# Softmax factors on a diagonal: prompt attention of a hybrid decoder step on one Trainium2 core

## The chip, the cores and the metric

The kernel runs on one core of one Trainium2 chip (trn2). The metric is the device time of one execution in microseconds; the median of three runs before the change is 3559.17 us (3544.91 to 3563.92).

## The reference

One inference step of a 4-layer decoder trunk for 512 prompt tokens and 8 sample tokens, width 1024. Layers 0 and 3 mix tokens by sparse attention, layer 1 by gated DeltaNet, layer 2 by a gated recurrence; each is followed by a convolutional FFN. The change lies in the attention of the prompt tokens. For every head there are three branches, and their outputs are summed with gates that depend on the token:

```python
s = jnp.where(m, einsum(q, k), NEG)        # selection branch; the window branch likewise
p = jax.nn.softmax(s, axis=-1)
o = gates[0] * o_c + gates[1] * (p_s @ v_s) + gates[2] * (p_w @ v_w)
```

For a prompt of 512 tokens all blocks are selected and all keys lie within the window, so both branches are causal attention over at most 512 keys, 16 heads of width 64, with different keys and values. The factor of a query's row is its gate divided by its sum of exponentials.

## The kernel before, in words

`trunk_program` (L2640) runs the stages one after the other. `nsa_attend` (L2117) is the attention of layers 0 and 3, some 214 us each. Its work is cut into 32 units: query tile i (0 to 3, 128 tokens each, outer loop) and head row t (0 to 7, two heads each, the halves g2=0 and g2=1). A unit has two steps, s=2u for the selection branch and s=2u+1 for the window branch; a step attends to i+1 key tiles of 128. The document calls the two steps of a unit a pair.

A step passes through these functions, each on its engine:
- `scores(s)` on TensorE (L2217, L2223): queries by keys into PSUM, then the causal mask as a product. Waits until the exponentials of step s-2 have emptied the bank.
- `maxima(s)` on VectorE (L2446): negated maxima of both halves.
- `exps(s)` on ScalarE (L2365): exponentials into `prob`, four slots of steps, with the sums in `total`.
- `factors(u)` on VectorE (L2455, L2458, L2463): reciprocal of four sums, times the gates; then four scalings of `prob` in place, one per step and half, 128 x (i+1)*128 elements each. The semaphore `scaled` counts steps.
- `turn(s)` on TensorE (L2234): waits for `scaled`, and for each half transposes i+1 blocks of `prob` with the identity into one PSUM bank (4 or 5). A half waits until the copy of the step before has emptied its bank.
- `copy_t(s, g2)` (ScalarE L2374, and VectorE L2471 for the second half of odd steps): PSUM to `prob_t`.
- `values(u)` on TensorE (L2243, L2250): the compressed branch and both steps' values by `prob_t`, accumulated in PSUM bank 6.
- `place(u)` on ScalarE (L2380) and `rest(u)` on VectorE (L2477): the output as two parts that sum to it.

The order of work on every engine is written out by hand. In iteration s of its loop TensorE issues `scores(s)`, `turn(s-3)`, and in odd iterations `values` of the unit before. VectorE issues `maxima(s)`, and in even iterations also `factors` of the unit that ended with step s-1, `copy_t(s-3)` and `rest`. ScalarE issues its copies of step s-3, then `exps(s)`. Between these stand pieces of the sample tokens' attention, at iterations that `KEYS_AT`, `TURNS_AT`, `VALUES_AT` and `JOIN_AT` (L2109) give: blocks of matmuls on TensorE (L2278, L2313), a transpose at the join (L2321), and small work on the others. From iteration 55 on ScalarE and GpSimd also split the first three output weight tiles in two parts (L205 and L209). The output projection (L173) follows the last units.

In the DeltaNet stage, which the change does not touch, line 1074 issues plain f32 products of 128x128 and line 1079 transposes of the same shape, in bursts of four.

Of the kernel before, what the change touches and what calls it, by code (L numbers as in the profile page):

```python
# [24 lines left out]
ALU = mybir.AluOpType  # L25
AX = mybir.AxisListType.X

P = 128
# [2088 lines left out]
def nsa_attend(nc, d, o, g, v, j):  # L2117
# [9 lines left out]
    with ExitStack() as ctx:  # L2127
        sc = Scope(nc, ctx, f"nsat{j}")
# [3 lines left out]
        prob = sc.sb("prob", [P, 4, 2, 512])  # L2132
# [3 lines left out]
        nmax = sc.sb("nmax", [P, 4, 2])  # L2136
        total = sc.sb("total", [P, 2, 2, 2])
        factor = sc.sb("factor", [P, 2, 2, 2])
        s_max = sc.sb("s_max", [P, 2])
        s_total = sc.sb("s_total", [P, 2])  # L2140
        s_factor = sc.sb("s_factor", [P, 3, 2])
# [5 lines left out]
        ps = sc.ps("ps", [P, 8, 512])  # L2147
# [2 lines left out]
        maxed = sc.sem("maxed")  # L2150
        exped = sc.sem("exped")
        factored = sc.sem("factored")
        scaled = sc.sem("scaled")
        turned = sc.sem("turned")
        copied = [sc.sem(f"copied{g2}") for g2 in range(2)]
        valued = sc.sem("valued")
# [53 lines left out]
        def _(pe):  # L2210
# [15 lines left out]

            def turn(s):
                i, t = units[s // 2]
                pe.wait_ge(scaled, s + 1)
                for g2 in range(2):  # L2230
                    if s >= 1:
                        pe.wait_ge(copied[g2], s)
                    for kt in range(i + 1):
                        mm = pe.transpose(ps[:, 4 + g2, kt * P:(kt + 1) * P], prob[:, s % 4, g2, kt * P:(kt + 1) * P], g.ident)  # L2234
                    mm.then_inc(turned, 1)

            def values(u):
# [89 lines left out]
            for s in range(steps + LAG + 1):  # L2327
                if s < steps:
                    scores(s)
                if 0 <= s - LAG < steps:  # L2330
                    turn(s - LAG)
                if 2 <= s - LAG <= steps and (s - LAG) % 2 == 0:
                    values((s - LAG) // 2 - 1)
                if s == 3:
                    new_scores()
                if s in KEYS_AT:
                    sample_keys(KEYS_AT.index(s))
                if s in TURNS_AT:
                    sample_turns(TURNS_AT.index(s))
                if s == TURNS_AT[2]:  # L2340
                    sample_new_turns()
                if s in VALUES_AT:
                    sample_values(VALUES_AT.index(s))
                if s == JOIN_AT + 2:
                    sample_join()
                if s >= steps + 1:
                    if s == steps + 1:
                        pe.wait_ge(exped, 2 * steps)
                        pe.wait_ge(s_lo, 1)
                    for kt in range(2 * (s - steps - 1), 2 * (s - steps)):  # L2350
                        project(kt)
# [83 lines left out]
        def _(dve):  # L2435
# [13 lines left out]
            def factors(u):  # L2449
                i, t = units[u]  # L2450
                dve.wait_ge(exped, 4 * u + 4)
                if u >= 2:
                    dve.wait_ge(scaled, 2 * u - 2)
                f = factor[:, u % 2]
                own.did(dve.reciprocal(f, total[:, u % 2]))  # L2455
                own.settle()
                gates = v.gate[:, i, 16:48].rearrange("p (b a t) -> p b a t", b=2, a=2)[:, :, :, t]
                dve.tensor_tensor(f, f, gates, ALU.mult).then_inc(factored, 1)  # L2458
                dve.wait_ge(factored, u + 1)
                for s in (2 * u, 2 * u + 1):  # L2460
                    for g2 in range(2):
                        p = prob[:, s % 4, g2, 0:(i + 1) * P]
                        ins = dve.tensor_scalar(p, p, factor[:, u % 2, s % 2, g2:g2 + 1], None, ALU.mult)  # L2463
                    ins.then_inc(scaled, 1)

            def copy_t(s):
                i, t = units[s // 2]
# [59 lines left out]
            for s in range(steps + LAG + 2):  # L2527
                if s < steps:
                    maxima(s)
                if s >= 2 and s % 2 == 0 and s <= steps:  # L2530
                    factors(s // 2 - 1)
                if 0 <= s - LAG < steps and (s - LAG) % 2 == 1:
                    copy_t(s - LAG)
                if 3 <= s - LAG and (s - LAG) % 2 == 1:
                    rest((s - LAG - 3) // 2)
                if s == 3:
                    keep_new()
                if s in KEYS_AT and KEYS_AT.index(s) % 2:
                    keep(KEYS_AT.index(s) // 2)
                if s == SOFTMAX_AT:  # L2540
                    sample_maxima()
                if s == TURNS_AT[0]:
                    sample_factors()
                if s == JOIN_AT:
                    sample_join()
                if s == JOIN_AT + 2:
                    sample_rest()
# [14 lines left out]
def nsa_stage(nc, d, o, g, layer):  # L2562
    j = layer // 3
    with ExitStack() as ctx:
        sc = Scope(nc, ctx, f"nsa{j}")
        v = Shared()
        [v.y_hi] = sc.below(("y_hi", [P, KT, N], F32R))
        v.qu = sc.sb("q_plain", [P, KT, N])
        v.qr = sc.sb("q_rotated", [P, KT, N])
        v.kv = sc.sb("kv", [P, 4, N])  # L2570
        v.vtn = sc.sb("v_tokens", [P, NCH + 1, 512])
        v.vt, v.vn = v.vtn[:, 0:NCH], v.vtn[0:B, NCH]
        v.gate = sc.sb("gate", [P, NCH, 48])
        v.gate_new = sc.sb("gate_new", [B, 48])
        v.cmp_p = sc.sb("cmp_prompt", [P, 4, PCMP])
        v.cmp_v = sc.sb("cmp_values", [PCMP, 2, P])
        v.out_c = sc.sb("out_c", [P, 2 * P])
        v.drop = sc.sb("drop_blocks", [P, 16])
        v.mine = sc.sb("own_sample", [P, B])
        v.in_pair = sc.sb("in_pair", [P, 2])  # L2580
        v.gate_s = sc.sb("sample_gates", [P, 3])
        v.table = sc.sb("page_table", [1, B * PAGES], I32)
        v.xn_flat = g.xn[:].rearrange("p t n -> p (t n)")
        v.pct = v.xn_flat[:, 0:1024].rearrange("p (i k n) -> p i k n", i=NCH, k=2)
        v.values_c = v.xn_flat[:, 1024:2048].rearrange("p (a k n) -> p a k n", a=2, k=KT)
        v.late_scratch = Scratch(v.xn_flat[:, 2048:])
        v.table_in = sc.sem("table_in")
        v.kv_in = [sc.sem(f"kv_in{x}") for x in range(2)]
        v.stored = sc.sem("stored")
        [v.ring] = sc.below(("ring", [P, RING, 1024], F32))  # L2590
        nsa_base(nc, d, o, g, v, layer, j)
        nsa_attend(nc, d, o, g, v, j)
# [272 lines left out]
```

## Time and profile before

| what | value |
|---|---|
| median of 3 runs | 3559.17 us |
| the profiled execution | 3565.68 us |
| its span, first to last instruction | 3564.0 us |
| mean granted TensorE clock | 0.945 |
| TensorE / weight loads busy | 89% / 83% |
| VectorE / ScalarE / GpSimd busy | 51% / 36% / 11% |

The profiled execution is 6.5 us longer than the median. In the profile a TensorE row is a record of one pass: PE is the matmul, PEld the load of its stationary operand, and the two overlap. Rows of the timeline merge neighbouring instructions of a kind, with their number after the x; the time of a merged row runs from the first start to the last end. Ends of matmuls are modelled, so the distance from one start to the next tells more of the rate than a record's length. The number in brackets is the engine's idle time ahead of the row, with what ended it.

### The profile page before, as it was taken

What the parts mean: (1) busy time and instruction counts of PE and PEld (TensorE: products, weight loads), DVE (VectorE), ACT (ScalarE), POOL (GpSimd) and SP (SyncE); (2) the same over time, 40 slices, a digit from 0 to 9 for tenths busy, and PEclk for the clock granted to TensorE, in tenths of its full rate; (3) what the DMA queues carried; (4) which work ended last, traced back from release to release, by engine and by line L of the source; (5) the groups of instructions that cost most, each with busy time, mean ns of one, the idle gap of its engine ahead of it and who ended that gap; (6) DMA issues with size and microseconds to landing.
All of it is one profiled execution on the core that took longest, in us unless ns stands there. A gap on an engine that the chain in (4) does not pass through costs nothing. (4 is left out here: it accounts for less than half of the span.)

```text
span 3564.0 us, 71225 instructions
## 1 busy us (share of the span) xinstructions
PE 3166.0 (89%) x29474; PEld 2951.3 (83%) x29474; DVE 1834.9 (51%) x3124; ACT 1292.8 (36%) x2225; POOL 389.0 (11%) x266
## 2 busy tenths in 40 slices
PE   6868889999889678778999897999988879889997
PEld 6865588999789678668999896999988745789997
DVE  2226526646489654436636485654522256456363
ACT  2226534323346323024324373432322245344232
POOL 2212120000034000020000131000022111200000
PEclk9989999999999899789999998999999989999999
DMA  6534313222222000114232323223265344042322
GB/s 190 182 98 161 102 51 133 89 100 73 69 74 81 5 0 0 77 71 147 84 102 74 97 78 103 93 86 104 76 151 168 100 154 132 31 146 75 104 82 66
DMA packets 146424, 339.10 MB, mean 95 GB/s; under 512 B 58212, under 2 KB 84452, under 8 KB 132468
## 3 DMA queue, kind: packets, MB, share of 16 engines
q1 hardware_dynamic: 137204, 296.03, 26.1%
q0 software_dynamic: 7424, 37.76, 2.9%
q8 instruction: 193, 3.16, 0.4%
q10 hardware_dynamic: 1536, 1.60, 0.2%
q14 instruction: 67, 0.55, 0.0%
HBM read 318.40 MB, written 32.12 MB: 98 GB/s over the span
## 5 line engine op out<-in xcount | busy, mean ns | idle before, releaser
L357 PE MATMUL ffn_ps<-ffn_x_hi_sb,ffn_w_hi_sb 128*128 128x260 f32 x2816 | 572.2, 284 | 40.2 <-DVE ffn_x_lo_sb L165 37.0
L357 PE MATMUL ffn_ps<-ffn_x_hi_sb,ffn_w_lo_sb 128*128 128x260 f32 x2816 | 570.0, 284 | 0.0
L357 PE MATMUL ffn_ps<-ffn_x_lo_sb,ffn_w_hi_sb 128*128 128x260 f32 x2816 | 569.4, 284 | 0.0
L357 PEld LDWEIGHTS ffn_ps<-ffn_x_hi_sb,ffn_w_hi_sb 128*128 128x128 f32 x2816 | 437.2, 190 | 45.0 <-issue 35.8
L357 PEld LDWEIGHTS ffn_ps<-ffn_x_hi_sb,ffn_w_lo_sb 128*128 128x128 f32 x2816 | 437.0, 190 | 0.0
L357 PEld LDWEIGHTS ffn_ps<-ffn_x_lo_sb,ffn_w_hi_sb 128*128 128x128 f32 x2816 | 436.0, 189 | 0.0
L397 ACT ACTIVATE ffn_w_hi_sb<-ffn_raw_sb 128x2048 fp32r<-128x2048 f32 (+2 forms) x152 | 256.9, 1690 | 349.0 <-PE ffn_ps L357 349.0
L449 DVE TENSOR_TENSOR ffn_w_lo_sb<-ffn_raw_sb,ffn_w_hi_sb 128x2048 fp32r<-128x2048 f32 (+2 forms) x152 | 305.0, 2006 | 47.3 <-ACT ffn_w_hi_sb L397 47.3
L415 ACT ACTIVATE ffn_pre_sb<-ffn_ps 128x520 f32<-128x520 f32 x176 | 106.6, 606 | 605.4 <-PE ffn_ps L357 316.5
L464 DVE SCALAR_TENSOR_TENSOR ffn_conv_sb<-ffn_pre_sb,ffn_conv_w_sb,ffn_conv_sb 128x512 f32<-128x512 f32 x176 | 132.3, 752 | 344.9 <-ACT ffn_conv_sb L417 344.9
L357 PE MATMUL ffn_ps<-ffn_inner_hi_sb,ffn_w_hi_sb 128*128 128x260 f32 x1408 | 283.9, 283 | 6.5 <-DVE ffn_inner_lo_sb L482 3.4
L357 PE MATMUL ffn_ps<-ffn_inner_lo_sb,ffn_w_hi_sb 128*128 128x260 f32 x1408 | 283.7, 283 | 0.0
L357 PE MATMUL ffn_ps<-ffn_inner_hi_sb,ffn_w_lo_sb 128*128 128x260 f32 x1408 | 282.9, 282 | 0.0
L357 PEld LDWEIGHTS ffn_ps<-ffn_inner_hi_sb,ffn_w_hi_sb 128*128 128x128 f32 x1408 | 216.9, 188 | 9.0 <-DVE ffn_w_lo_sb L449 4.8
L357 PEld LDWEIGHTS ffn_ps<-ffn_inner_hi_sb,ffn_w_lo_sb 128*128 128x128 f32 x1408 | 216.9, 188 | 0.0
L357 PEld LDWEIGHTS ffn_ps<-ffn_inner_lo_sb,ffn_w_hi_sb 128*128 128x128 f32 x1408 | 216.7, 188 | 0.0
L502 DVE TENSOR_TENSOR all_x_t_sb<-all_x_t_sb,ffn_ps 128x520 f32<-128x520 f32 x64 | 44.5, 696 | 282.4 <-PE ffn_ps L357 282.4
L2446 DVE TENSOR_REDUCE nsat_nmax_sb<-nsat_ps 128x2 f32<-128x256 f32 (+3 forms) x128 | 104.9, 821 | 132.1 <-PE nsat_ps L2223 132.0
L2234 PE MATMUL nsat_ps<-all_consts_sb,nsat_prob_sb 128*128 128x128 f32 x640 | 109.9, 291 | 49.5 <-DVE nsat_prob_t_sb L2471 25.9
L2365 ACT ACTIVATE nsat_prob_sb<-nsat_ps,nsat_nmax_sb 128x128 f32<-128x128 f32 (+3 forms) x256 | 132.7, 525 | 42.0 <-DVE nsat_nmax_sb L2446 40.3
L209 POOL TENSOR_TENSOR gdnp_w_lo_sb<-gdnp_w_raw_sb,gdnp_w_hi_sb 128x1024 fp32r<-128x1024 f32 x32 | 84.0, 2627 | 551.5 <-ACT gdnp_w_hi_sb L205 551.5
L2374 ACT ACTIVATE nsat_prob_t_sb<-nsat_ps 128x128 f32<-128x128 f32 (+3 forms) x192 | 82.2, 437 | 169.9 <-PE nsat_ps L2234 169.7
(451 smaller groups left out, 6310.9 us busy)
## 6 DMA issues: line engine op xcount, KB each, us to landing
ffn_raw_sb<-ffn_w_in SPq DMA_DIRECT2D x88, 1024.0 KB, 5.0
ffn_raw_sb<-ffn_w_out SPq DMA_DIRECT2D x32, 768.0 KB, 4.3
nsa_ring_sb<-sel_pages SPq DMA_DIRECT2D x160, 128.0 KB, 2.4
ffn_raw_sb<-ffn_w_out SPq DMA_DIRECT2D x32, 640.0 KB, 4.0
nsab_w_raw_sb<-nsa_w_in SPq DMA_DIRECT2D x32, 512.0 KB, 4.4
nsab_page_slot_sb<-cmp_pages SPq DMA_DIRECT2D x64, 256.0 KB, 3.8
all_xn_t_sb<-cmp_pages SPq DMA_DIRECT2D x64, 256.0 KB, 3.9
gdnp_w_raw_sb<-gdn_w_in SPq DMA_DIRECT2D x32, 512.0 KB, 3.9
```

What stands on the lines that cost most here:

```text
L209: eng.tensor_tensor(self.lo[:, u % self.slots], self.raw[:, u % self.raws], self.hi[:, u % self.slots], ALU.subtract).then_inc(self.lo_don ...
L357: mm = pe.matmul(psf[:, bank + h, 0:H], wp[:, w[0], w[1]:w[1] + P], xp[:, h * H:(h + 1) * H], start=start and k == 0, stop=stop and k == 2)
L397: act.activation(w_hi[:, s, 0:size], raw[:, s, 0:size], ACT.Copy).then_inc(hi_done, 1)
L415: act.activation(pre[:, s, vg, 2:2 + N].rearrange("p (h n) -> p h n", h=2), src, ACT.Copy)
L449: dve.tensor_tensor(w_lo[:, s, 0:size], raw[:, s, 0:size], w_hi[:, s, 0:size], ALU.subtract).then_inc(lo_done, 1)
L464: own.did(dve.scalar_tensor_tensor(y[:, 0:T], x[:, 1:1 + T], w[1], y[:, 0:T], ALU.mult, ALU.add))
L502: dve.tensor_tensor(x, x, psf[:, 2 * (m % 4):2 * (m % 4) + 2, 0:H], ALU.add).then_inc(added, 1)
L2234: mm = pe.transpose(ps[:, 4 + g2, kt * P:(kt + 1) * P], prob[:, s % 4, g2, kt * P:(kt + 1) * P], g.ident)
L2365: act.activation(prob[:, s % 4, g2, 0:(i + 1) * P], ps[:, 2 * (s % 2) + g2, 0:(i + 1) * P], ACT.Exp, bias=nmax[:, s % 4, g2:g2 + 1], accum ...
L2374: act.activation(prob_t[:, s % 4, g2, 0:(i + 1) * P], ps[:, 4 + g2, 0:(i + 1) * P], ACT.Copy).then_inc(copied[g2], 1)
L2446: dve.tensor_reduce(nmax[:, s % 4, :], ps[:, 2 * (s % 2):2 * (s % 2) + 2, 0:(i + 1) * P], AX, ALU.max, negate=True).then_inc(maxed, 1)
```

## The change

The factors no longer scale `prob`. VectorE instead multiplies the identity by the factors of one step, for both halves in one operation (128x256), into the new tile `spread`, which holds four steps. `turn` becomes a plain f32 product of a block of `prob` (stationary) with this diagonal matrix (moving), so that the scaled and transposed block comes out. The semaphore `spread_out` takes the place of `scaled`, and the write of `spread` waits until the turn that read the slot four steps earlier is done.

```diff
--- before.py
+++ after.py
@@ -2136,6 +2136,7 @@
         nmax = sc.sb("nmax", [P, 4, 2])
         total = sc.sb("total", [P, 2, 2, 2])
         factor = sc.sb("factor", [P, 2, 2, 2])
+        spread = sc.sb("spread", [P, 2, 2, 2, P])
         s_max = sc.sb("s_max", [P, 2])
         s_total = sc.sb("s_total", [P, 2])
         s_factor = sc.sb("s_factor", [P, 3, 2])
@@ -2150,7 +2151,7 @@
         maxed = sc.sem("maxed")
         exped = sc.sem("exped")
         factored = sc.sem("factored")
-        scaled = sc.sem("scaled")
+        spread_out = sc.sem("spread_out")
         turned = sc.sem("turned")
         copied = [sc.sem(f"copied{g2}") for g2 in range(2)]
         valued = sc.sem("valued")
@@ -2226,12 +2227,13 @@
 
             def turn(s):
                 i, t = units[s // 2]
-                pe.wait_ge(scaled, s + 1)
+                pe.wait_ge(spread_out, s + 1)
                 for g2 in range(2):
                     if s >= 1:
                         pe.wait_ge(copied[g2], s)
                     for kt in range(i + 1):
-                        mm = pe.transpose(ps[:, 4 + g2, kt * P:(kt + 1) * P], prob[:, s % 4, g2, kt * P:(kt + 1) * P], g.ident)
+                        mm = pe.matmul(ps[:, 4 + g2, kt * P:(kt + 1) * P], prob[:, s % 4, g2, kt * P:(kt + 1) * P],
+                                       spread[:, s // 2 % 2, s % 2, g2, :], start=True, stop=True)
                     mm.then_inc(turned, 1)
 
             def values(u):
@@ -2449,19 +2451,20 @@
             def factors(u):
                 i, t = units[u]
                 dve.wait_ge(exped, 4 * u + 4)
+                f = factor[:, u % 2]
                 if u >= 2:
-                    dve.wait_ge(scaled, 2 * u - 2)
-                f = factor[:, u % 2]
+                    dve.wait_ge(spread_out, 2 * u - 2)
                 own.did(dve.reciprocal(f, total[:, u % 2]))
                 own.settle()
                 gates = v.gate[:, i, 16:48].rearrange("p (b a t) -> p b a t", b=2, a=2)[:, :, :, t]
                 dve.tensor_tensor(f, f, gates, ALU.mult).then_inc(factored, 1)
                 dve.wait_ge(factored, u + 1)
                 for s in (2 * u, 2 * u + 1):
-                    for g2 in range(2):
-                        p = prob[:, s % 4, g2, 0:(i + 1) * P]
-                        ins = dve.tensor_scalar(p, p, factor[:, u % 2, s % 2, g2:g2 + 1], None, ALU.mult)
-                    ins.then_inc(scaled, 1)
+                    if s >= 4:
+                        dve.wait_ge(turned, 2 * (s - 3))
+                    dve.tensor_tensor(spread[:, u % 2, s % 2], g.ident.rearrange("p (o n) -> p o n", o=1).to_broadcast([P, 2, P]),
+                                      f[:, s % 2].rearrange("p (g o) -> p g o", o=1).to_broadcast([P, 2, P]),
+                                      ALU.mult).then_inc(spread_out, 1)
 
             def copy_t(s):
                 i, t = units[s // 2]
```

## Rows read from the trace of the kernel before

**Rows 1.** The page: busy time of the engines, share of the span, instructions
```profile
PE 3166.0 (89%) x29474; PEld 2951.3 (83%) x29474; DVE 1834.9 (51%) x3124; ACT 1292.8 (36%) x2225; POOL 389.0 (11%) x266
```

**Rows 2.** Waits of TensorE, 262 to 476 us: us in total, times, longest
```profile
PE nsat_ps L2234 <- DVE nsat_prob_t_sb L2471: 11.9, 23, 0.7
PE nsat_ps L2234 <- DVE nsat_prob_sb L2463: 11.7, 23, 2.0
```

**Rows 3.** Timeline of TensorE, layer 0, one pair at i=3: start us, us
```profile
424.16 1.13 PE L2217 MATMUL nsat_ps<-nsa_kv_sb,nsa_q_rotated_sb 64*128 64x512 f32 x4
...
425.33 1.09 PE L2234 MATMUL nsat_ps<-all_consts_sb,nsat_prob_sb 128*128 128x128 f32 x8
426.35 1.13 PE L2217 MATMUL nsat_ps<-nsa_kv_sb,nsa_q_rotated_sb 64*128 64x512 f32 x4
...
427.92 0.66 PE L2234 MATMUL nsat_ps<-all_consts_sb,nsat_prob_sb 128*128 128x128 f32 x4 [0.33 <-DVE nsat_prob_sb L2463]
429.31 0.66 PE L2234 MATMUL nsat_ps<-all_consts_sb,nsat_prob_sb 128*128 128x128 f32 x4 [0.74 <-DVE nsat_prob_t_sb L2471]
429.90 0.44 PE L2243 MATMUL nsat_ps<-all_xn_t_sb 128*64 128x128 f32 x4
...
432.01 0.70 PE L2217 MATMUL nsat_ps<-nsa_kv_sb,nsa_q_rotated_sb 64*128 64x512 f32 x2
```

**Rows 4.** Timeline of VectorE in the same pair
```profile
426.78 0.17 DVE L2458 TENSOR_TENSOR nsat_factor_sb<-nsat_factor_sb,nsa_gate_sb 128x4 f32<-128x4 f32 x1
426.98 1.67 DVE L2463 TENSOR_SCALAR nsat_prob_sb<-nsat_prob_sb,nsat_factor_sb 128x512 f32<-128x512 f32 x4
428.57 0.69 DVE L2471 COPY nsat_prob_t_sb<-nsat_ps 128x512 f32<-128x512 f32 x1
```

**Rows 5.** Timeline of TensorE in the DeltaNet stage
```profile
1231.53 0.60 PE L1079 MATMUL gdnc_ps<-all_consts_sb,gdnc_inv_t_sb 128*128 128x128 f32 x4
1231.97 1.06 PE L1074 MATMUL gdnc_ps<-gdnc_inv_t_sb,gdnc_mask_sb 128*128 128x128 f32 x8
```

**Rows 6.** Groups of VectorE by line and shape: count, busy us, mean ns, idle
```profile
L1176 DVE TENSOR_TENSOR gdnc_mask_sb<-gdnc_lower_sb,all_consts_sb 128x512 f32<-128x512 f32 x24 | 15.4, 685 | 0.0
```

**Rows 7.** Stretches of pairs: us, TensorE busy (records), granted clock, DMA share, GB/s
```profile
288.02:291.60 3.58, 2.90 (x34) 1.00 0.88 263
318.90:323.91 5.01, 4.20 (x47) 1.00 0.02 8
323.91:329.67 5.76, 5.76 (x63) 1.00 0.01 3
334.67:341.53 6.86, 6.05 (x63) 1.00 0.95 306
378.03:384.46 6.43, 5.49 (x61) 1.00 0.53 160
384.46:391.53 7.07, 7.07 (x91) 1.00 0.80 237
...
432.01:454.30 22.29, 17.85 (x140) 0.79 0.22 72
3032.61:3056.74 24.13, 17.54 (x139) 0.79 0.18 66
```

**Rows 8.** Timeline of VectorE in a pair at i=1
```profile
320.77 1.14 DVE L2463 TENSOR_SCALAR nsat_prob_sb<-nsat_prob_sb,nsat_factor_sb 128x256 f32<-128x256 f32 x4
```

**Rows 9.** Stretches around the falls of the clock in layer 0, same columns
```profile
434.89:438.30 3.41, 1.68 (x16) 1.00 0.47 154
438.30:441.71 3.41, 3.41 (x32) 0.50 0.02 5
448.54:455.37 6.83, 6.16 (x44) 0.50 0.36 130
```

**Rows 10.** Timelines of VectorE and GpSimd in layer 3
```profile
3047.54 3.81 DVE L2463 TENSOR_SCALAR nsat_prob_sb<-nsat_prob_sb,nsat_factor_sb 128x512 f32<-128x512 f32 x4
3048.72 2.34 POOL L209 TENSOR_TENSOR nsat_w_lo_sb<-nsat_w_raw_sb,nsat_w_hi_sb 128x1024 fp32r<-128x1024 f32 x1 [1.24 <-ACT nsat_w_hi_sb L205]
```

## The prediction

> **What bounds the kernel now.** I read the page first: TensorE is busy for 89% of the span [rows 1], but that is an average over stages, and the change touches one stage, the prompt attention of layers 0 and 3, from 262 to 476 us and again from 2863 to about 3088 us. There the view of waits shows that TensorE's matmul row stands idle for two causes that the change touches: the turns of line 2234 wait for VectorE's scalings (L2463) and for its copy of turned probabilities (L2471), 11.7 and 11.9 us in layer 0 [rows 2]. So the question is whether the time that the change takes from VectorE is worth more than what it gives to TensorE.
>
> The answer must be read from one pair of steps (selection and window of one head row). At query tile i=3 a pair lasts from 424.16 to 432.01, 7.85 us [rows 3]. The parts, from start to start: scores 1.17, turn of the step before 1.02, scores 1.57, turn 1.98, values 2.11. The first two show what scores and a turn cost without a wait; so the second scores-to-turn hides a wait of 0.40 and the second turn one of 0.96. TensorE's own work in the pair is 7.85-1.36 = 6.49 us. The chain that makes the waits is on VectorE [rows 4]: maxima, reciprocal, gate product, then from 426.98 the scalings, and the copy only at 428.57, because it is queued behind all four scalings (1.59 us). The first turn half starts at 427.92 when one step is scaled, the second at 429.31 when the copy is done.
>
> **What is added on TensorE.** The transpose of a 128x128 f32 block is one weight load and one matmul record. In the DeltaNet stage both forms stand side by side [rows 5]: four transposes (L1079) are 4 records and the next work starts 0.44 us later; four plain f32 products of the same shape (L1074) are 8 records. The 8 last 1.06 us and the 4 last 0.60, so each record more takes (1.06-0.60)/4 = 0.115 us, against 0.44/4 = 0.11 of a transpose. So a product has two passes where a transpose has one, and a pass takes 0.11 us either way at full clock. The change turns 320 transposes per layer (2 halves x 2 steps x 8 rows x (1+2+3+4) blocks) into products: 640 passes more in the two layers, 640 x 0.11 = 71 us of TensorE work. Bounds per pass: (1.09-0.66)/4 = 0.108 from the turns of this stage [rows 3] and 0.115; I take 0.11.
> A rule of the Trainium skill gives another figure. It says (TensorE: Matmul & The Clock Gate, Terms) that the transpose mode is four times as fast for fp32. By it three passes would come on top of each transpose, some 211 us. The two rows contradict it for the spacing: the ratio is two.
>
> **What is removed and added on VectorE.** Per pair the four scalings go (1.59 us from start to start at i=3) and two products of the identity with broadcast factors come, 128x256 each. No row has that shape. A two-input operation with a broadcast operand takes 0.685 us at 128x512 [rows 6], one of 4 columns 0.17 [rows 4]; between them 256 columns give 0.42. Successive operations overlap by 0.08 (the scalings last 1.67, the copy starts after 1.59), so 0.34 each. Bounds 0.17 and 0.685; I take 0.34 as it is halfway in columns. The diagonal of the first step is then ready 3.2 us after the pair's start at i=3 (426.98+0.42 less 424.16), and the copy starts 0.9 us earlier. The reciprocal and the gate product stay. The new wait for `turned` of four steps earlier is met long before: that turn was issued in the last pair. ScalarE's exponentials, its waits and its copies stay, as do all DMAs.
>
> **The pair after, tile by tile.** I lay TensorE's own work plus the new passes against the VectorE chain.
> - i=3: 6.49 + 16 x 0.11 = 8.25. The second scores end at 1.17+1.89+1.17 = 4.2, after the diagonal (3.2), and the copy (about 3.7) is done before the second half wants it (5.1): no wait is left, TensorE is the bound. Before 7.85, so +0.39. Four such pairs per layer: +1.6.
> - i=2: a pair with one block of sample work in it shows no waits, 7.07 us, and at i=1 that block costs 6.86-5.01 = 1.85 [rows 7]; own work 5.22, plus 12 passes 1.32 = 6.54 against 6.43: +0.1. Three pairs and a mixed one: +0.3.
> - i=1: own work 5.76-1.85 = 3.91, plus 8 x 0.11 = 4.79, against 5.01 [rows 7]. Here the copy still ends last: it comes some 0.38 us earlier (four scalings of 256 columns, 1.14-0.08 = 1.06 [rows 8], less 0.68), but two more passes follow it: about -0.15. Six pairs, two of them mixed: -0.9.
> - i=0: 3.58, TensorE busy 2.90 [rows 7]; 0.44 fits into its idle time, and four scalings of 128 columns (some 0.2 each, by the step from 512 to 256) are about as long as two diagonals: 0, with -0.2 for two mixed pairs.
> - Pairs in which sample blocks or the tail fill TensorE already pay in full. Per layer: 6 passes at the start, most at half clock, 1.1; two at i=0, 0.9; two at i=1, 1.75; the sample turns at i=2, 12 passes less a wait of some 0.5, 0.8; two at i=2, 2.6; one between, 1.5; the last three turns 2.6, of which 1.4 replaces waits, 1.2. Sum 9.9.
> Sum per layer 1.6+0.3-0.9-0.2+9.9 = 10.7, for both **+21**.
>
> **What comes back.** Two pairs per layer are far longer than 7.85: 22.29 and 24.13 us for two [rows 7]. In them the granted clock is 0.50 (1.2 GHz) from 438.30 to 441.71 and from 448.54 to 455.37; in the 3.41 us before the first fall TensorE was busy for 1.68 only [rows 9], since its waits were at their longest there. The reason is that GpSimd's split of output weights (L209) runs at that time and VectorE's work with two SBUF streams stands still: four scalings that start at 3047.54 take 3.81 us instead of 1.67, the last caught by the GpSimd operation that starts at 3048.72 [rows 10]. The gate product ahead of them was held too: GpSimd's earlier operation ended 1.24 us before 3048.72, at 3047.48, and the scalings start right after. After the change there are two operations, over in 0.8 us, so they end before 3048.72, and TensorE has 16 passes more to fill each pair. I expect the clock to stay at 2.4 GHz there. The two pairs then take 2 x 8.25, some 0.25 for the transpose of the sample join, and, as an estimate, 0.75 for the gate product that is still held: 17.5. That is -4.8 and -6.6, and -0.5 for the next pair in layer 0, whose first microsecond (454.30 to 455.37) ran at half clock: **-12**.
> The Trainium skill also says (TensorE: Matmul & The Clock Gate, Part 4: PE-mode transpose) that transposes do not count as TensorE work for the clock the way matmuls do; by it the change would hold the clock up more surely still. The trace can't separate that: the clock was 1.00 through most of the stage with turns in it. It alters nothing in the sum.
>
> Net: +21-12 = **+9 us**. The profiled execution took 3565.7 us (span 3564.0), 6.5 above the median of the three runs, 3559.2; on the median it makes 3568. That is +0.26%, inside the 0.5% (18 us) below which a measurement of this kernel tells nothing from no change.
>
> **Rivals.**
> - The half clock stays in those pairs (slower). Place: the turns after iterations 57 and 59 of each layer. The waits there come from GpSimd and the gate product stays caught by it (about 0.7 us), which speaks for it; the shorter VectorE part against. It decides if a wait of over a microsecond in the second turn outlives the change. Then the 12 us don't come and the new passes there cost double, some 4 us: +25, 3584. Chance 0.15.
> - The waits stay and all passes are paid: +71, 3630. It needs the diagonal a full microsecond later than 3.2 at i=3; nothing on VectorE is that long. 0.03.
> - The product costs one pass like the transpose, so the change only shortens VectorE's chain (faster). Then the waits shrink by 0.8 at i=3, 0.6 at i=2, 0.38 at i=1, some 8 us per layer, and the clock gains 12: -27, 3532. The rows of L1074 speak against it. 0.03.
> - Four passes instead of two (what the rule above would make of a product), at 0.11 each: 71 x 2 more over the forecast, since nothing is left to absorb them: about 3710. 0.02.
> - Smaller shifts of other half-clock stretches (the first 15 us of the stage run at 0.5) by a few us either way: 0.07.
> The forecast itself has 0.70, from 3551 to 3577 (diagonals at their bounds move i=1 by 2 us in all, full-cost places by 4, the clock's part by 5).
>
> **How the numbers follow.** Likeliest 3568. The range 3551 to 3586 takes in the slow-clock rival and leaves out the others. Slower by over 0.5%: 0.11 from that rival, 0.03+0.02: 0.16. Faster: 0.03 and 0.01 of small shifts: 0.04. Within: 0.80.
>
> **What would show it.** 1280 turn records in place of 640; the i=3 pair 8.2 to 8.3 us with no idle time before turns; i=1 about 4.85; sample pair at i=1 at 6.6; two diagonals of some 0.42 us; granted clock 1.00 through both long pairs. If a half-clock stretch stands at 438 or 3039 us, or the i=3 pair is under 8 us, I was wrong.

## The result and the profile after

The changed kernel takes 3573.3 us (median of 10 runs, 3565.8 to 3577.3) against 3558.6 before (10 runs, 3544.9 to 3567.3). The ratio is 1.0042, with a 95% interval of 1.0027 to 1.0057: 15 us slower. The interval leaves out 1, so the change is a real but small loss, below the 0.5% that the prediction called no change. The forecast was 9 us, and the time lies inside its range of 3551 to 3586.

The page's line of engine totals, to be laid beside [rows 1]:

```profile
PE 3223.2 (90%) x30114; PEld 3027.8 (85%) x30114; DVE 1804.5 (51%) x2996; ACT 1287.5 (36%) x2225; POOL 387.4 (11%) x266
```

TensorE has 640 records more and VectorE 128 instructions fewer. Both traces can be cut into stages by the first TensorE record that writes each stage's PSUM tile; cut so, the attention stage takes in its output projection. It takes 274.2 and 275.3 us in layers 0 and 3, before 266.2 and 267.6. That is +8.0 and +7.7, together 15.7, about what the medians show (14.7). Apart from the FFN of layer 0 (+1.7) no stage between them moves by more than 0.1 us up to the base projections of layer 3. But the base projections ahead of each attention stage, whose code is the same, take 243.9 and 245.2 against 247.7 and 246.8. Over the profiled runs of this study they lie anywhere from 240.4 to 248.6 us, with 38 to 54 us at half clock. So the span of one profile says little here, and the attention stage's length is the measure used below, beside the medians. It is not free of the clock either: its first 15 to 18 us run at half clock in both kernels.

The timeline of TensorE in the pair at i=3 that answers to [rows 3]:

```profile
429.90 1.13 PE L2218 MATMUL nsat_ps<-nsa_kv_sb,nsa_q_rotated_sb 64*128 64x512 f32 x4
...
431.07 2.05 PE L2235 MATMUL nsat_ps<-nsat_spread_sb,nsat_prob_sb 128*128 128x128 f32 x16
433.05 1.13 PE L2218 MATMUL nsat_ps<-nsa_kv_sb,nsa_q_rotated_sb 64*128 64x512 f32 x4
...
434.22 2.05 PE L2235 MATMUL nsat_ps<-nsat_spread_sb,nsat_prob_sb 128*128 128x128 f32 x16
436.20 0.44 PE L2245 MATMUL nsat_ps<-all_xn_t_sb 128*64 128x128 f32 x4
...
438.32 0.70 PE L2218 MATMUL nsat_ps<-nsa_kv_sb,nsa_q_rotated_sb 64*128 64x512 f32 x2
```

The pair is 429.90 to 438.32, 8.42 us against 7.85. Neither turn has idle time in brackets, both halves run on as 16 records, and each turn takes 1.98 us from start to start where the first took 1.02. The view of waits for the stretch 262 to 485 us shows what is left of the 11.7 and 11.9 us of [rows 2]; the wait for the copy is gone altogether:

```profile
PE nsat_ps L2235 <- DVE nsat_spread_sb L2465: 1.2, 2, 0.6
```

VectorE's timeline in the same pair (to [rows 4]), two diagonals and the copy behind them:

```profile
432.72 0.76 DVE L2465 TENSOR_TENSOR nsat_spread_sb<-all_consts_sb,nsat_factor_sb 128x256 f32<-128x256 f32 x2
433.40 0.68 DVE L2474 COPY nsat_prob_t_sb<-nsat_ps 128x512 f32<-128x512 f32 x1
```

The copy starts 0.68 us after the first diagonal, before 1.59. The two groups of the new lines over the whole span:

```profile
L2235 PE MATMUL nsat_ps<-nsat_spread_sb,nsat_prob_sb 128*128 128x128 f32 x1280 | 180.9, 288 | 4.0 <-DVE nsat_spread_sb L2465 2.6
```

```profile
L2465 DVE TENSOR_TENSOR nsat_spread_sb<-all_consts_sb,nsat_factor_sb 128x256 f32<-128x256 f32 x128 | 48.7, 422 | 2.2
```

The stretches that answer to [rows 7]: a pair at i=0, at i=1, at i=1 with a block of sample work in it, at i=2, at i=3, then the two long pairs of layer 0 and those of layer 3 (us, TensorE busy, granted clock, DMA share, GB/s):

```profile
288.65:292.28 3.63, 3.50 (x39) 1.00 0.82 259
317.38:322.29 4.91, 4.91 (x54) 1.00 0.00 0
322.29:329.05 6.76, 6.76 (x70) 1.00 0.06 15
379.40:386.06 6.66, 6.66 (x72) 1.00 0.51 160
429.90:438.32 8.42, 8.42 (x89) 1.00 0.01 2
438.32:456.09 17.77, 17.20 (x171) 1.00 0.18 60
3048.14:3065.92 17.78, 17.21 (x172) 1.00 0.19 62
```

Against before: +0.05 at i=0, -0.10 at i=1, +1.00 at i=1 with sample work (6.76 for 5.76), +0.23 at i=2, +0.57 at i=3. The long pairs, which took 22.29 and 24.13 us with a clock of 0.79 on average, take 17.8 at a clock of 1.00. The half clock of [rows 9] is gone from them in both layers: 9.2 and 10.2 us of it stood there before, none after.

### The profile page after: what moved, and what is told of

Same layout as the page of the kernel before. It is cut to its first block and busy times, and to the rows that moved or that the text cites. A ratio compares the mean times of both kernels' runs of the same rounds, so it can differ in the third digit from the quotient of the medians.

```text
span 3572.6 us, 72437 instructions
## 1 busy us (share of the span) xinstructions
PE 3223.2 (90%) x30114; PEld 3027.8 (85%) x30114; DVE 1804.5 (51%) x2996; ACT 1287.5 (36%) x2225; POOL 387.4 (11%) x266
## 5 line engine op out<-in xcount | busy, mean ns | idle before, releaser
L2235 PE MATMUL nsat_ps<-nsat_spread_sb,nsat_prob_sb 128*128 128x128 f32 x1280 | 180.9, 288 | 4.0 <-DVE nsat_spread_sb L2465 2.6
L2235 PEld LDWEIGHTS nsat_ps<-nsat_spread_sb,nsat_prob_sb 128*128 128x128 f32 x1280 | 155.1, 193 | 20.0 <-DVE nsat_spread_sb L2465 6.2
```

The lines of the kernel that those rows point to most:

```text
L2235: mm = pe.matmul(ps[:, 4 + g2, kt * P:(kt + 1) * P], prob[:, s % 4, g2, kt * P:(kt + 1) * P], spread[:, s // 2 % 2, s % 2, g2, :], start=T ...
```

## The experiments

Ratios are to the kernel before, measured in turn on the same chip. The rows come from four such sessions, in which the kernel before had medians of 3558.6 (the changed kernel), 3557.4 (the next four rows), 3559.4 (the four after them) and 3554.7 us (the last two). Between sessions the ratio compares, and not the median. The attention stage's length in layers 0 and 3 is from each profiled run.

| kernel | median us | ratio, 95% interval | stage, us |
|---|---|---|---|
| before | 3558.6 | 1 | 266.2, 267.6 |
| changed | 3573.3 | 1.0042 (1.0027 to 1.0057) | 274.2, 275.3 |
| VectorE's part alone | 3527.8 | 0.9914 (0.9898 to 0.9931) | 248.8, 251.4 |
| TensorE's part alone | 3592.5 | 1.0097 (1.0081 to 1.0114) | 283.2, 285.3 |
| copy between the scalings | 3549.1 | 0.9977 (0.9964 to 0.9989) | 262.8, 262.8 |
| diagonals in fp32r | 3525.7 | 0.9915 (0.9898 to 0.9931) | 252.1, 251.9 |
| copy and rest between | 3529.3 | 0.9924 (0.9907 to 0.9940) | 254.6, 252.6 |
| fp32r, copy and rest between | 3524.4 | 0.9905 (0.9889 to 0.9922) | 249.4, 248.6 |
| changed, copy and rest between | 3574.9 | 1.0038 (1.0024 to 1.0053) | 273.5, 274.4 |
| late splits | 3547.5 | 0.9972 (0.9960 to 0.9984) | 260.4, 261.1 |
| copy and rest between, late splits | 3525.6 | 0.9918 (0.9904 to 0.9931) | 250.9, 249.7 |
| fp32r, all of these | 3515.5 | 0.9891 (0.9876 to 0.9906) | 245.7, 245.9 |

**VectorE's part alone.** The diagonals are made, but the turn is a transpose again. This kernel leaves the softmax factors of the two branches out of its result.

```diff
-  mm = pe.matmul(ps[...], prob[...], spread[:, s // 2 % 2, s % 2, g2, :], start=True, stop=True)
+  mm = pe.transpose(ps[...], prob[...], g.ident)
```

> The diagonals are made and waited for, but the turns transpose with the identity, so the probabilities are not normalised: this leaves the softmax factors of the two branches out. It is VectorE's part of the change alone, without the second passes. Theory (the change trades a shorter VectorE chain for passes that TensorE has to work off): pairs of 7.1 us at i=3, 5.8 at i=2, 4.6 at i=1, no half clock in the attention stage, some 27 us less than before: 3532. Rival (what keeps the clock up in the two long pairs of each layer is TensorE's added work, not the shorter chain): half clock stands there as before, and the time is some 16 us less than before: 3543. Rival (VectorE's scalings never mattered): 3559.

Stretches: a pair at i=1, a pair at i=3, the long pairs of layer 0 and of layer 3.

```profile
311.91:316.54 4.63, 4.20 (x47) 1.00 0.98 352
416.11:423.05 6.94, 6.72 (x72) 1.00 0.00 0
423.05:439.60 16.55, 13.84 (x139) 1.00 0.20 65
3005.84:3024.08 18.24, 15.52 (x140) 0.91 0.25 78
```

4.63, 6.94, and no half clock in layer 0; in layer 3 one fall of 3.4 us remained (0.91 in the mean). The time, 30 us under before, is near the theory's 27. Scalings taken off VectorE are worth that much as long as TensorE is given nothing in return. The second rival, that the scalings never mattered, falls. So does the first in its strict form, since the clock held in layer 0, and for all but 3.4 us in layer 3, without one added pass.

**TensorE's part alone.** The scalings stay, the turn is a plain product with the identity.

```diff
-  mm = pe.transpose(ps[...], prob[...], g.ident)
+  mm = pe.matmul(ps[...], prob[...], g.ident, start=True, stop=True)
```

> The scalings stay on VectorE, and the turns are plain f32 products with the unscaled identity: TensorE's part of the change alone. Theory: i=3 is bound by TensorE and has the pair of the changed kernel, 8.4 us; at i=2, 1 and 0 the copy behind four scalings still ends last, 6.8, 5.3 and 3.7 us. Some 3 to 4 us per layer over the changed kernel, 3580, if the clock stays at 2.4 GHz in the two long pairs; 3590 if VectorE's scalings, caught by GpSimd's splits, bring the half clock back. Rival (a product costs TensorE nothing extra where it waits anyway): 3565 or less.

Stretches: a pair at i=1, a pair at i=3, the long pairs of both layers.

```profile
314.75:320.02 5.27, 5.17 (x54) 1.00 0.89 314
435.22:443.64 8.42, 8.42 (x89) 1.00 0.01 2
443.64:466.56 22.92, 19.32 (x172) 0.93 0.22 70
3060.03:3084.02 23.99, 20.39 (x172) 0.86 0.20 67
```

5.27 and 8.42 us as expected, and at i=3 exactly the pair of the changed kernel: there TensorE is the bound whoever does the scaling. Part of the half clock stayed (0.93 and 0.86 in the mean), and the total is 3592.5, 35 us over before. The two parts of the change are worth -30 and +35 alone and +15 together, not +5. The waits of TensorE can be given away only once: the second passes fill them, and then the shorter chain on VectorE has nothing left to shorten in an ordinary pair at i=3. From this kernel to the changed one it still takes 0.15 us off a pair at i=2 (6.81 to 6.66), 0.36 at i=1 (5.27 to 4.91), and 5 to 6 us off the two long pairs.

**Diagonals in fp32r.** The probabilities and the diagonals are held in fp32r, which rounds both.

```diff
-  prob = sc.sb("prob", [P, 4, 2, 512])
+  prob = sc.sb("prob", [P, 4, 2, 512], F32R)
...
-  spread = sc.sb("spread", [P, 2, 2, 2, P])
+  spread = sc.sb("spread", [P, 2, 2, 2, P], F32R)
```

> The changed kernel with the probabilities and the diagonals in fp32r: this rounds both more coarsely. Theory (the price of the change is the second pass of a plain f32 product): turn records fall from 1280 to 640, and the kernel is as fast as VectorE's part alone, about 3532. Rival (products cost more than transposes for another reason, loads or the moving diagonal): 1280 records or longer ones, 3573.

The group of the turns, and the stretches of a pair at i=3 and of the long pairs:

```profile
L2235 PE MATMUL nsat_ps<-nsat_spread_sb,nsat_prob_sb 128*128 128x128 f32 x640 | 109.3, 290 | 22.3 <-DVE nsat_spread_sb L2465 12.1 <-DVE nsat_prob_t_sb L2474 8.7 <-ACT nsat_prob_t_sb L2376 1.0
```

```profile
411.16:418.11 6.95, 6.75 (x73) 1.00 0.00 0
418.11:436.12 18.01, 15.36 (x140) 0.92 0.23 74
```

640 records where the changed kernel has 1280, a pair of 6.95 us, and 3525.7 us: as fast as VectorE's part alone within either interval. The same multiplications by the same diagonals cost nothing over a transpose when they take one pass. This settles what turns a gain of 30 us into a loss of 15: the second pass of a plain f32 product, and not the diagonal as an operand or the new semaphore.

**The order on VectorE.** In the kernel before, the second half's copy stands behind four scalings. Here it stands behind two.

```diff
     ins.then_inc(scaled, 1)
+    if s == 2 * u and u >= 1:
+        copy_t(s - 1)
...
-    if 0 <= s - LAG < steps and (s - LAG) % 2 == 1:
+    if s > steps and (s - LAG) % 2 == 1 and s - LAG < steps:
         copy_t(s - LAG)
```

> The kernel before with one move: VectorE's copy of turned probabilities comes after the first step's two scalings and not after all four. Nothing else. If the second wait in each pair is the copy queued behind the scalings, as the rows say, the pair falls by about two scalings: 7.85 to 7.1 at i=3, 6.43 to 5.8 at i=2, 5.0 to 4.5 at i=1, 3.6 to 3.2 at i=0; some 10 us per layer, 3539, and 3527 if the half clock goes as well. Rival (the first wait, for the scaling itself, takes over or the later scalings are now late): under 8 us in all.

TensorE's timeline in a pair at i=3, the second turn and what follows, and the stretches of that pair and the long pairs:

```profile
418.73 1.25 PE L2234 MATMUL nsat_ps<-all_consts_sb,nsat_prob_sb 128*128 128x128 f32 x8 [0.33 <-DVE nsat_prob_sb L2463]
420.31 0.44 PE L2243 MATMUL nsat_ps<-all_xn_t_sb 128*64 128x128 f32 x4 [0.33 <-DVE nsat_y_lo_sb L2479]
```

```profile
414.96:422.43 7.47, 6.81 (x73) 1.00 0.00 0
422.43:445.85 23.42, 17.74 (x140) 0.78 0.19 69
```

The turn's two halves now run on as one row of eight records, but the values behind them wait for VectorE's L2479, the rest of the output (`rest`), which is still queued behind the last two scalings. The pair is 7.47 us and not 7.1: half of the gain went into a wait that stood next in line on the same engine. The expectation had not followed `rest`. The total of 3549.1, ratio 0.9977, lies at the rival's 8 us. The long pairs of layer 0 took 1.1 us more than before (23.42 for 22.29) with about as much half clock; those of layer 3 took 23.43 for 24.13.

**Copy and rest between.** The same edit, with `rest(u - 2)` directly behind the copy and taken out of its old place.

```diff
     if s == 2 * u and u >= 1:
         copy_t(s - 1)
+        if u >= 2:
+            rest(u - 2)
```

> The kernel before with both the copy and the rest of the output placed behind the first step's two scalings. The run with the copy alone gave 8 us, since the values then waited for the rest, which stood behind the last two scalings (0.4 us in every pair at i=3). Theory: that wait goes, the pair falls to 7.1 us at i=3, 5.9 at i=2, 4.5 at i=1, and the kernel to 3535 to 3540. Rival: another wait ends there (the output's high part on ScalarE), 3549 as with the copy alone.

```profile
413.31:420.38 7.07, 6.75 (x73) 1.00 0.00 0
420.38:440.76 20.38, 16.64 (x140) 0.83 0.22 68
```

7.07 us, and 3529.3 us in all (by the ratio 3532 beside a kernel before of 3558.6), some 4 to 6 us better than the expectation's near end. This is the kernel before in plain f32, with two calls moved, and it gains about what the fp32r diagonals gained (0.9924 and 0.9915, intervals overlapping), without any rounding.

**The same move in the changed kernel and in its fp32r form.** The edit is the same, with the diagonals in the place of the scalings.

> The changed kernel with the same move. Theory (TensorE is the bound there, no wait is left to take away except at i=0): no difference from the changed kernel, 3573 within 3 us. Rival (VectorE's order still sets the pairs): as much less as in the other two, 10 us or more.

```profile
286.50:289.89 3.39, 3.30 (x39) 1.00 0.88 282
430.79:439.21 8.42, 8.42 (x89) 1.00 0.01 2
```

A pair at i=3 is 8.42 us with and without it; of the plain pairs only those at i=0 moved, from 3.63 to 3.39. The ratio 1.0038 can't be told from 1.0042. So VectorE's order no longer sets the pairs of the changed kernel from i=1 on, where TensorE is the bound.

> The fp32r diagonals with the copy and the rest between the two diagonals. In the fp32r run a pair at i=3 still waits 0.43 us in the second turn, at i=2 some 0.5, at i=1 0.7: the copy starts after both diagonals. Theory: it starts 0.34 us earlier, so the pair falls from 6.95 to 6.6 at i=3 and by 0.3 at i=2 and i=1; some 18 ordinary pairs per layer, 12 us in all, 3514. Rival (the second diagonal now comes too late for the next pair, or the copy has to wait for its turn and holds the second diagonal up): 3525 or more.

```profile
411.73:418.38 6.65, 6.65 (x72) 1.00 0.00 0
418.38:438.10 19.72, 16.98 (x140) 0.83 0.20 58
```

The ordinary pair at i=3 did what was forecast, 6.65 us, with TensorE busy for all of it. But the total fell to 3524.4 and not to 3514; the ratio's interval overlaps that of the fp32r run without the move. The stage is shorter by 2.7 and 3.3 us, half of the 6 per layer that were expected. One reason is the count: pairs at i=0 to 2 that a block of sample work fills kept their length (5.77 us at i=1, 7.09 at i=2, with and without the move), one pair at i=2 grew in both layers (6.43 to 6.79), and the 18 of the expectation took such pairs in. The other is in layer 0 alone. There the long pairs grew from 18.01 to 19.72 us, with a clock of 0.83 against 0.92; in layer 3 the two runs have 18.14 and 18.17:

```profile
3000.90:3019.07 18.17, 15.43 (x140) 0.91 0.22 66
```

So that the shorter order lengthened the stretch beside it is seen in one layer of one profile, and is not shown as an effect of the order.

**Late splits.** The kernel before, with the three splits of output weights (ScalarE's high part, and with it GpSimd's L209) behind the last exponentials.

```diff
-    if s == JOIN_AT:
-        act.wait_ge(s_sliced, 12)
-        w.lead(act, 0)
     if s == JOIN_AT + 2:
         sample_place()
-        w.lead(act, 1)
-    if s == JOIN_AT + 3:
-        w.lead(act, 2)
+    if s == steps:
+        act.wait_ge(s_sliced, 12)
+        w.lead(act, 0)
+        w.lead(act, 1)
+        w.lead(act, 2)
```

> The kernel before, with the first three splits of output weights (ScalarE and GpSimd) put behind the last exponentials. Theory (the two long pairs of each layer are long because GpSimd's splits hold VectorE's scalings, and the half clock follows from that wait): they take 8.1 and 7.9 us, 16 instead of 22 to 24, and no clock of 0.5 stands there; the projection at the end waits for its weights, 4 to 8 us. The total says little: 3550 to 3565. Rival (sample join or something else makes them long): they stay at over 20 us, with the half clock.

Stretches: an ordinary pair at i=3, the long pairs of layer 0, those of layer 3.

```profile
421.14:428.99 7.85, 6.79 (x72) 1.00 0.00 0
428.99:445.57 16.58, 13.85 (x139) 1.00 0.01 2
3018.70:3035.28 16.58, 13.85 (x140) 1.00 0.00 1
```

The ordinary pair is untouched, the long ones fall to 16.58 us in both layers, at clock 1.00. No engine got less work and no wait of an ordinary pair changed, so the splits are what made them long, and the half clock followed from that. ScalarE's high parts moved along with GpSimd's, so the run shows the two together; that VectorE's gate product is held until GpSimd's operation ends (last section) points to GpSimd's. The projection at the end gave back about 1 us and not the 4 to 8 expected: the long pairs are 5.7 and 7.6 us shorter, the stage 5.8 and 6.5, and in layer 0 the next pair is 0.5 shorter as well. With that the median, 3547.5, came out below the expected 3550 to 3565.

**Everything together.** Two kernels: the one before in plain f32 with copy and rest between and late splits; and the fp32r diagonals with both.

> The kernel before in plain f32, with the copy and the rest between the scalings and the first three splits of output weights behind the last exponentials: both order changes, no diagonal. The two long pairs took 20.4 us with the order change alone (layer 0) and should take 7.06 each, 0.3 for the join and some 0.6 for the wait of the late splits' run in the second: 15. Theory: 5 us per layer less than with the order change alone (3529), 3519 to 3522. Rival (what the pairs gain is lost at the projection, which waits for its weights): 3529.

> The fp32r diagonals with both order changes. The two long pairs took 19.7 us and should take 14; theory: 3513 to 3516. Rival (as above): 3524.

The long pairs of layer 0, first in plain f32, then in fp32r:

```profile
421.51:437.00 15.49, 13.74 (x140) 1.00 0.01 2
```

```profile
416.44:430.92 14.48, 13.72 (x139) 1.00 0.01 2
```

15.49 and 14.48 us, near the 15 and 14 expected, both at full clock. The first kernel ended at 3525.6, some 5 us above its expectation; by its ratio it would stand at 3529 beside a kernel before of 3558.6, which is the rival's value. Its stage is 3.7 and 2.9 us shorter than without late splits, where the long pairs gained 4.9 and 3.8, so the projection took back about 1 us a layer. But the ratios are 0.9918 and 0.9924 with overlapping intervals, and whether the total gained stays open. The second took 3515.5, ratio 0.9891, the lowest of all: 39 us or 1.1% under the kernel before of its own session. Its interval too overlaps that of the fp32r kernel with the order change alone (0.9905), while its stage is shorter by 3.7 and 2.7 us. In plain f32 the lowest is the first, 0.8% under the kernel before.

## Why the prediction was right, point by point

- *The passes.* 640 records more, as counted. The mechanism was right and the term was a little small. A turn of eight blocks takes 1.98 us after and 1.02 before, 0.96 more where the forecast had 8 x 0.11 = 0.88. With the other sizes the excess is the same: at i=2 a turn of six blocks takes 1.53 against 0.80, +0.73 for a forecast of 0.66. In the records the first product of a turn comes 0.21 us ahead of the second and the first transpose 0.165; from then on the distances are 0.112 and 0.109. So part of the excess is the wider first gap, once a turn, and part the spacing. The upper bound of [rows 5], 0.115, would have given 0.92 for eight more passes, still under 0.96.
- *That is the step that was mis-sized.* 16 turns of each size a layer, at 0.05, 0.06, 0.07 and 0.08 us from i=0 to i=3, are some 4 us, part of it hidden in waits at i=0. The forecast had +4.7 per layer, (21-12)/2, and measured were +8.0 and +7.7. It is also why i=3 came to 8.42 and not 8.25, i=2 to 6.66 and not 6.54, and the pair with sample work at i=1 to 6.76 and not 6.6.
- *The diagonals.* They took 0.422 us on average against 0.42 by interpolation, and 0.34 from start to start.
- *The waits.* Gone at i=3 and i=2, TensorE the bound, as forecast. At i=1 too TensorE is busy for all 4.91 us, where the forecast let the copy end last (4.85): the path was wrong there, and that the size was nearly the same is luck. The plain pairs at i=1 gave back about 0.4 us a layer and not 0.9. At i=0 the forecast was no change and 0.05 us came.
- *The rule of four passes.* The trace has 1280 records of turns at nearly the old spacing, and a whole turn at i=3 takes 1.9 times as long as a transposed one. The Trainium skill says that the transpose mode is four times as fast for fp32 (TensorE: Matmul & The Clock Gate, Terms). This trace does not agree: read as four passes, it would have given 2560 records or as much time, and a kernel near 3710 us.
- *What came back.* The forecast was -12 from the long pairs. They took 17.77 and 17.78 us against 22.29 and 24.13, and in layer 0 the half clock at the start of the next pair is gone too (0.5 us): -11.4. That the cause was GpSimd's splits holding VectorE was argued from [rows 10]; the late splits bear it out, with ScalarE's part of the splits not told apart. As forecast, the gate product is still held in the changed kernel, and the diagonals behind it are done at 3062.06, before GpSimd's next operation starts:

```profile
3060.05 1.21 DVE L2460 TENSOR_TENSOR nsat_factor_sb<-nsat_factor_sb,nsa_gate_sb 128x4 f32<-128x4 f32 x1
3061.30 0.76 DVE L2465 TENSOR_TENSOR nsat_spread_sb<-all_consts_sb,nsat_factor_sb 128x256 f32<-128x256 f32 x2
```

```profile
3062.48 2.37 POOL L209 TENSOR_TENSOR nsat_w_lo_sb<-nsat_w_raw_sb,nsat_w_hi_sb 128x1024 fp32r<-128x1024 f32 x1 [1.24 <-ACT nsat_w_hi_sb L205]
```

  But the caught scaling of [rows 10] is a matter of layer 3 alone. In layer 0 of the kernel before the four scalings took their usual 1.68 us, and only the gate products were held:

```profile
446.88 1.68 DVE L2463 TENSOR_SCALAR nsat_prob_sb<-nsat_prob_sb,nsat_factor_sb 128x512 f32<-128x512 f32 x4
```

  There the larger part of the cost was the clock, by an estimate from the rows: work that fills 9.2 us at half clock fills 4.6 at full clock, so up to 4.6 of the 5.7 us that the late splits took off the pairs are the clock's. That the shorter VectorE part holds the clock is shown for layer 0 by VectorE's part alone; for layer 3 it did not quite suffice there (0.91). In the changed kernel, which has the added passes too, no half clock stood in either layer. How the two share it is not settled. TensorE's part alone makes products of all turns of the prompt's probabilities, and half-clock stretches still stood in its long pairs, where TensorE was busy for 19.32 of 22.92 us. That speaks for the waits as the cause and against the kind of work, but it is one case. The Trainium skill says that a transpose doesn't count as busy TensorE time the way a matmul does (TensorE: Matmul & The Clock Gate, Part 4: PE-mode transpose); no run here shows it.
- *The rivals.* The half clock did not stay. The waits did not stay. The one-pass product is not what plain f32 does; in fp32r it is real, and gave 3525.7 where the rival had 3532.

## What to carry to other kernels

Idle time of the engine that bounds a stage can be used once. The added passes are some 77 us of TensorE's work (an estimate: 640 at 0.112 and 128 turns at 0.045 for the first gap). Added alone they cost 35 us, since waits took in the rest; added to the kernel whose waits the shorter VectorE part had already cut, they cost 45 (3573.3 against 3527.8). So price the new work and the relief together, and not as two sums. Look first at what is queued ahead of the awaited instruction on its own engine; moving a copy and the rest of the output forward gave a ratio of 0.9924 without an instruction more. And count passes, not matmuls, before replacing a transpose by a product: two in plain f32, one in fp32r where its rounding can be borne, which no run here measures.

## What the runs showed of the hardware that was not expected

- A turn's first product stands 0.21 us ahead of the next, a first transpose 0.165, so that short bursts of products pay about 0.05 us each over the spacing of 0.112.
- Some of VectorE's work stood still while GpSimd ran an operation of 2.35 us, down to a product of four columns. The kernel before, layer 3, GpSimd's and VectorE's timelines:

```profile
3045.13 2.35 POOL L209 TENSOR_TENSOR nsat_w_lo_sb<-nsat_w_raw_sb,nsat_w_hi_sb 128x1024 fp32r<-128x1024 f32 x1 [9.09 <-ACT nsat_w_hi_sb L205]
```

```profile
3046.30 1.21 DVE L2458 TENSOR_TENSOR nsat_factor_sb<-nsat_factor_sb,nsa_gate_sb 128x4 f32<-128x4 f32 x1
```

  The product took 1.21 us, not the 0.17 of [rows 4], and it ends with GpSimd's operation (3047.51 and 3047.48). The reciprocal just ahead of it, also under GpSimd's operation, took 0.18 as elsewhere, and a reduction from PSUM 1.23. Of the scalings in these pairs only one was held. In layer 3 the fourth started 0.01 us after GpSimd's operation and took 2.62 us instead of 0.48. In layer 0 the two started within 0.01 us of each other at 448.08; there the scaling took its 0.48, and GpSimd's operation 2.69 instead of 2.35. A difference of that size decided over 2 us of VectorE's time.
- Three such operations a layer, by way of the waits and then the clock, made 22.29 and 24.13 us of two pairs that take 16.58 with the splits moved.
- The length of an untouched stage (the base projections ahead of the attention) varied by 8 us between profiled runs: 240.4 us with 42 us at half clock, 248.6 with 54.
